# Two passes for the sample rows of a down product, and one shared accumulation for the last two blocks of a SwiGLU

### Which function is being tuned?

```python
D_MODEL, SEQ, DEC_BATCH, D_FF, EPS = 1024, 1024, 8, 2816, 1e-6

def rmsnorm(x, g):
    y = x * lax.rsqrt(jnp.mean(x * x, axis=-1, keepdims=True) + EPS)
    return y * g

def layer_tail(x, o_a, o_b, lp):
    o = jnp.concatenate([rmsnorm(o_a, lp['out_norm_a']), rmsnorm(o_b, lp['out_norm_b'])], axis=-1)
    x = x + o @ lp['w_out']
    h = rmsnorm(x, lp['norm2_g'])
    return x + (jax.nn.silu(h @ lp['w_gate']) * (h @ lp['w_up'])) @ lp['w_down']

y_prompt, y_sample = rmsnorm(xp, final_norm_g), rmsnorm(xs, final_norm_g)   # (1, 1024, 1024), (8, 1, 1024)
```

### What was edited?

In stage 5 the low part of the 8 sample rows is also written by VectorE, with one more 128x8 subtraction per block, right behind their high part (`act_high` is 8 columns wider). The sample tile's half is then two matmuls: one with the 16 columns high and low against the high weights, which yields 16 rows, and one of the 8 high columns against the low weights. Rows 8 to 15 of `x_all`'s sample tile, zeroed by GpSimd at the start, collect the low parts. The down products of blocks 20 and 21 accumulate in the same bank halves, six matmuls for a prompt half, so that each half is added once; the sample tile comes first. After the second prompt tile, four float32 matmuls against a piece of the identity join rows 0 to 7 and 8 to 15, and VectorE copies the sum back. The final scaling runs two tiles behind the adds, in nine output buffers, the sample tile fifth. One turn of the loop over blocks is written out.

```diff
@@ stage1_sync
+                if t == NT:
+                    sp.wait_ge(gate_raw, 1)
                 sp.dma_start(x_all[0:rows(t), t, :], x_dram(t)).then_inc(x_in[t], 16)
@@ stage1_pool
         chain.link(pool.memset(minus_half[:, :], -0.5))
+        chain.link(pool.memset(x_all[0:2 * NB, NT, :], 0.0))
@@ stage 5
-    y_out = [at(D * i, [D], regC) for i in range(2)]
+    act_high = [rounded("act_high0", [P, TOK + NB], "kT_space", 2 * TOK), rounded("act_high1", [P, TOK + NB], "v_all")]
+    DOWN = list(range(XT))
+    LAST = [NT] + list(range(NT))
+    FINAL = list(range(4)) + [NT] + list(range(4, NT))
+    y_out = [at(D * i, [D], hT_flat) for i in range(8)] + [at(0, [D], regC)]
@@ stage5_sync
-        for t in range(XT):
-            sp.wait_ge(y_normed, t + 1)
+        for k, t in enumerate(FINAL):
+            sp.wait_ge(y_normed, k + 1)
...
-            sp.dma_start(dst, y_out[t % 2][0:rows(t), :]).then_inc(y_stored[t % 2], 16)
+            sp.dma_start(dst, y_out[k][0:rows(t), :]).then_inc(y_stored[k % 2], 16)
@@ stage5_tensor
-            for t in range(XT):
-                n = rows(t)
-                ah, al = (a[s][:, P * t:P * t + n] for a in (act_high, act_low))
                 for half in range(2):
...
-                    pe.matmul(out, ah, wh, start=True, stop=False)
-                    pe.matmul(out, ah, wl, start=False, stop=False)
-                    pe.matmul(out, al, wh, start=False, stop=True).then_inc(y_ready, 1)
+        def down_tile(s, out, t, half, first, last):
+            n = rows(t)
+            cols = slice(512 * half, 512 * half + 512)
+            high, low = act_high[s][:, P * t:P * t + n], act_low[s][:, P * t:P * t + n]
+            wh, wl = w_high[s][2][:, 0, cols], w_low[s][2][:, 0, cols]
+            if t < NT:
+                pe.matmul(out[0:n, cols], high, wh, start=first, stop=False)
+                pe.matmul(out[0:n, cols], high, wl, start=False, stop=False)
+                return pe.matmul(out[0:n, cols], low, wh, start=False, stop=last)
+            both = act_high[s][:, P * t:P * t + 2 * n]
+            pe.matmul(out[0:2 * n, cols], both, wh, start=first, stop=False, skip_group_check=True)
+            return pe.matmul(out[0:n, cols], high, wl, start=False, stop=last, skip_group_check=True)
+
+        def down_last():
+            pe.wait_ge(act_high_ready, (NJ - 2) * 3 + 3)
+            pe.wait_ge(act_low_ready, (NJ - 2) * 3 + 3)
+            pe.wait_ge(wd_high, NJ - 1)
+            pe.wait_ge(wd_low, NJ - 1)
+            for p in range(2):
+                for half in range(2):
+                    pe.wait_ge(y_added, (NJ - 2) * YH + (2 * p + half - 3))
+                    down_tile(0, y_bank(0, p), LAST[p], half, True, False)
+            pe.wait_ge(act_high_ready, (NJ - 1) * 3 + 3)
+            pe.wait_ge(act_low_ready, (NJ - 1) * 3 + 3)
+            pe.wait_ge(wd_high, NJ)
+            pe.wait_ge(wd_low, NJ)
+            for p, t in enumerate(LAST):
+                for half in range(2):
+                    if p >= 2:
+                        pe.wait_ge(y_added, (NJ - 2) * YH + (2 * p + half - 3))
+                        down_tile(0, y_bank(0, p), t, half, True, False)
+                    down_tile(1, y_bank(0, p), t, half, False, True).then_inc(y_ready, 1)
+                if p == 2:
+                    join_sample()
+
+        def join_sample():
+            pe.wait_ge(y_added, (NJ - 2) * YH + 2)
+            for half in range(2):
+                cols = slice(512 * half, 512 * half + 512)
+                for part in range(2):
+                    ins = pe.matmul(bank[0][0:NB, cols], ident[0:2 * NB, NB * part:NB * part + NB],
+                                    x_all[0:2 * NB, NT, cols], start=(part == 0), stop=(part == 1))
+            ins.then_inc(gu_ready, 1)
...
-        with pe.Fori(0, (NJ - 2) // 2) as i:
+        with pe.Fori(0, (NJ - 4) // 2) as i:
...
-        down(NJ - 1, 1, False)
+        gate_up(NJ - 2, 0)
+        down(NJ - 3, 1, False)
+        gate_up(NJ - 1, 1)
+        down_last()
@@ stage5_vector
+                    if c == 3:
+                        cols = slice(TCH * 2, SEQ)
+                        sample = slice(SEQ, TOK)
+                        dve.tensor_tensor(act_high[s][:, TOK:TOK + NB], act_raw[s][:, sample],
+                                          act_high[s][:, sample].bitcast(F32), ALU.subtract)
                     dve.tensor_tensor(act_low[s][:, cols], act_raw[s][:, cols], act_high[s][:, cols].bitcast(F32), ALU.subtract)\
                        .then_inc(act_low_ready, 1)
...
+        def take_joined():
+            dve.wait_ge(gu_ready, NJ * 3 + 1)
+            dve.tensor_copy(x_all[0:NB, NT, :], bank[0][0:NB, :]).then_inc(silu_ready, 1)
...
-            if t >= 2:
-                dve.wait_ge(y_stored[t % 2], 16 * (t // 2))
...
-        for t in range(XT + 1):
-            if t < XT:
-                add_tile(NJ - 1, 1, t, False)
-            if t >= 1:
-                final_norm(t - 1)
+        for p in range(XT + 2):
+            if p < XT:
+                add_tile(NJ - 2, 0, p, order=LAST)
+            if p == 4:
+                take_joined()
+            if p >= 2:
+                final_norm(p - 2)
```

More of the change, by code:

```diff
@@ L2184, in build_program, with y_rows, y_bank @@
     act_low = [rounded(f"act_low{i}", [P, TOK], "kT_space", TOK * i) for i in (0, 1)]
-    act_high = [rounded("act_high0", [P, TOK], "kT_space", 2 * TOK), rounded("act_high1", [P, TOK], "v_all")]
-    y_out = [at(D * i, [D], regC) for i in range(2)]
+    act_high = [rounded("act_high0", [P, TOK + NB], "kT_space", 2 * TOK), rounded("act_high1", [P, TOK + NB], "v_all")]
[3 more added lines that the diff above has]
+    y_out = [at(D * i, [D], hT_flat) for i in range(8)] + [at(0, [D], regC)]
+    def y_rows(t):
+        return P if t < NT else 2 * NB
+    def y_bank(s, p):
+        return bank[2 + (s + p) % 2]
     sq_y = at(7168, [D])
@@ L2265, in down @@
             pe.wait_ge(wd_low, j + 1)
-            for t in range(XT):
-                n = rows(t)
-                ah, al = (a[s][:, P * t:P * t + n] for a in (act_high, act_low))
+            for p, t in enumerate(DOWN):
                 for half in range(2):
[L2270 to L2274, removed]
-                    pe.matmul(out, ah, wh, start=True, stop=False)
-                    pe.matmul(out, ah, wl, start=False, stop=False)
-                    pe.matmul(out, al, wh, start=False, stop=True).then_inc(y_ready, 1)
+                    if not (first and j == 0 and p < 2):
+                        pe.wait_ge(y_added, j * YH + (2 * p + half - 3))
+                    down_tile(s, y_bank(s, p), t, half, True, True).then_inc(y_ready, 1)
@@ L2333, in stage5_scalar @@
         step(NJ - 1, 1, last=True)
-        for t in range(XT):
+        for k, t in enumerate(FINAL):
             n = rows(t)
-            act.wait_ge(y_added, (NJ - 1) * YH + 2 * t + 2)
-            if t:
-                act.wait_ge(y_squared, t)
+            if t < NT:
+                act.wait_ge(y_added, (NJ - 2) * YH + 2 * t + 4)
+            else:
+                act.wait_ge(silu_ready, NJ * 3 + 1)
+            if k:
+                act.wait_ge(y_squared, k)
             act.activation(sq_y[0:n, :], x_all[0:n, t, :], ACT.Square, accum_out=ssf[0:n, t:t + 1]).then_inc(y_squared, 1)
@@ L2352, in stage5_pool @@
         low_down(NJ - 1, 1)
-        for t in range(XT):
+        for k, t in enumerate(FINAL):
             n = rows(t)
-            pool.wait_ge(y_squared, t + 1)
+            pool.wait_ge(y_squared, k + 1)
             inv_rms(pool, chain.link, ssf[0:n, t:t + 1], rf[0:n, t:t + 1], D).then_inc(y_inv, 1)
@@ L2367, in gate_mul, with add_tile, final_norm @@
                     dve.wait_ge(act_high_ready, j * 3 + c)
+                    if c == 3:
[3 more added lines that the diff above has]
+                                          act_high[s][:, sample].bitcast(F32), ALU.subtract)
                     dve.tensor_tensor(act_low[s][:, cols], act_raw[s][:, cols], act_high[s][:, cols].bitcast(F32), ALU.subtract)\
                        .then_inc(act_low_ready, 1)
-        def add_tile(j, s, t, first):
-            n = rows(t)
+        def add_tile(j, s, p, first=False, order=DOWN):
+            t = order[p]
+            n = y_rows(t)
             for half in range(2):
                 x = x_all[0:n, t, 512 * half:512 * half + 512]
-                dve.wait_ge(y_ready, j * YH + (2 * t + half + 1))
+                dve.wait_ge(y_ready, j * YH + (2 * p + half + 1))
                 if not first:
-                    dve.wait_ge(y_added, j * YH + (2 * t + half + 1 - YH))
-                dve.tensor_tensor(x, x, bank[2 + (s + t) % 2][0:n, 512 * half:512 * half + 512], ALU.add).then_inc(y_added, 1)
+                    dve.wait_ge(y_added, j * YH + (2 * p + half + 1 - YH))
+                dve.tensor_tensor(x, x, y_bank(s, p)[0:n, 512 * half:512 * half + 512], ALU.add).then_inc(y_added, 1)
+        def take_joined():
```

(27 more changed lines are left out.)

### What did one profiled run look like?

How to read it: one execution, slowest core, us unless ns; L and a number is a source line. 1 busy time by engine, 2 the same in 40 slices (tenths; PEclk the granted TensorE clock), 3 DMA queues, 4 the chain that set the end, 5 groups by cost and what they waited for, 6 DMA issues and landing times.

```text
span 1726.1 us, 26703 instructions
## 1 busy us (share of the span) xinstructions
PE 1615.5 (94%) x9869; PEld 1393.1 (81%) x9869; DVE 809.0 (47%) x1506; ACT 497.7 (29%) x1038; POOL 491.7 (28%) x491
## 2 busy tenths in 40 slices
PE   7999999897679899998999999999999999999995
PEld 7989998684357677675769999889998899889993
DVE  5673211422227899995353333443335333453337
ACT  6222222221106676675243111211111111211112
POOL 3462332513115444452121211221113111221112
PEclk9999999997878999999999999999999999999998
DMA  5130225217220000003101211112111211112102
GB/s 202 51 152 26 77 64 130 86 57 216 78 68 7 5 4 4 4 1 147 37 1 50 62 37 37 36 45 65 36 36 36 64 46 36 36 36 73 36 12 99
DMA packets 97896, 99.04 MB, mean 57 GB/s; under 512 B 6776, under 2 KB 83161, under 8 KB 97721
## 3 DMA queue, kind: packets, MB, share of 16 engines
q1 hardware_dynamic: 79706, 77.61, 14.9%
q0 software_dynamic: 4880, 12.96, 2.6%
q10 hardware_dynamic: 13232, 7.41, 1.5%
HBM read 90.81 MB, written 11.34 MB: 59 GB/s over the span
## 4 chain that ended last, share of the span: by engine, by line
PE 82%; DVE 8%; issue 3%; ACT 2%; DMA 2%; POOL 2%; ACTq 1%; POOLq 0%; DVEq 0%
PE bankpair L2248 10%; PE bankpair L2250 10%; PE bankpair L2249 10%; PE bankpair L2275 5%; PE bankpair L2276 5%; PE bankpair L2277 5%; PE bankpair L365 4%; PE bankpair L366 4%; PE bankpair L369 4%; PE bankpair L1008 3%; PE bankpair L1788 3%; PE bankpair L1868 2%; PE bankpair L1869 2%; PE bankpair L1870 2%; PE bankpair L1757 2%
## 5 line engine op out<-in xcount | busy, mean ns | idle before, releaser
L2248 PE MATMUL bankpair<-h2T_high,w_high 128*128 128x344 f32 x1056 | 337.6, 320 | 0.0
L2250 PE MATMUL bankpair<-h2T_high,w_low 128*128 128x344 f32 x1056 | 337.1, 319 | 0.0
L2249 PE MATMUL bankpair<-h2T_low,w_high 128*128 128x344 f32 x1056 | 337.0, 319 | 0.0
L2299 POOL TENSOR_TENSOR w_low<-work,w_high 128x1024 fp32r<-128x1024 f32 x44 | 105.2, 2412 | 566.8 <-ACT w_high L2294 566.6
L2378 DVE TENSOR_TENSOR x_all<-x_all,bankpair 128x512 f32<-128x512 f32 (+1 forms) x396 | 251.8, 681 | 1.6
L2364 DVE TENSOR_TENSOR kT_space<-kT_space,bankpair 128x344 f32<-128x344 f32 x66 | 33.8, 513 | 451.3 <-ACT kT_space L2312 451.3
L2312 ACT ACTIVATE kT_space<-bankpair 128x344 f32<-128x344 f32 x66 | 30.2, 458 | 624.2 <-PE bankpair L2250 624.2
L2248 PEld LDWEIGHTS bankpair<-h2T_high,w_high 128*128 128x128 f32 x1056 | 198.6, 188 | 2.9
L2249 PEld LDWEIGHTS bankpair<-h2T_low,w_high 128*128 128x128 f32 x1056 | 198.2, 188 | 0.8
L2250 PEld LDWEIGHTS bankpair<-h2T_high,w_low 128*128 128x128 f32 x1056 | 198.4, 188 | 0.0
L365 PE MATMUL bankpair<-win_high,h_high 128*128 128x256 f32 (+2 forms) x648 | 187.6, 290 | 0.4 <-POOL win_low L530 0.4
(11 more groups left out here) (313 smaller groups left out, 2805.6 us busy)
## 6 DMA issues: line engine op xcount, KB each, us to landing
work<-in_w_gate SPq DMA_DIRECT2D x22, 512.0 KB, 5.0
work<-in_w_up SPq DMA_DIRECT2D x22, 512.0 KB, 6.3
work<-in_w_down SPq DMA_DIRECT2D x22, 512.0 KB, 3.8
x_all<-in_x_prompt SPq DMA_DIRECT2D x15, 512.0 KB, 11.1
work<-in_w_in SPq DMA_DIRECT2D x7, 1024.0 KB, 5.3
work<-in_cache_kv_cmp SPq DMA_DIRECT2D x32, 128.0 KB, 3.1
work<-in_cache_kv_cmp POOLq DMA_DIRECT2D x32, 128.0 KB, 3.5
work<-in_cache_kv_slc POOLq DMA_DIRECT2D x32, 128.0 KB, 3.8
```

Source lines behind the costliest of these rows:

```text
L2248: pe.matmul(out, wh, high, start=(k == 0), stop=False)
L2249: pe.matmul(out, wh, low, start=False, stop=False)
L2250: ins = pe.matmul(out, wl, high, start=False, stop=(k == KD - 1))
L2299: pool.tensor_tensor(w_low[s][x], w_raw[s][x], w_high[s][x].bitcast(F32), ALU.subtract).then_inc(gu_low, 1)
```

### How fast was the old version?

| | before |
|---|---|
| median of 3 runs | 1729.6 us (1726.56 to 1730.88) |
| the profiled execution | 1727.93 us, its span 1726.1 us |
| TensorE busy with matmuls | 1615.5 us, 94% of the span |
| VectorE busy | 809.0 us, 47% |
| ScalarE / GpSimd busy | 497.7 us / 491.7 us |
| 1658.4 to 1681.4 us (gate and up of the last block) | PE busy 23.00 of 23.00 us |
| 1681.38 to 1694.0 us (down product of block 20) | PE busy 12.62 of 12.62 us, VectorE 11.73 us |
| 1694.0 to 1707.0 us | PE busy 10.96 of 13.00 us, VectorE 12.13 us |
| 1707.0 to 1726.0 us | PE busy 3.23 of 19.00 us, VectorE 11.04 us |

### What was expected?

TensorE was taken to bound the blocks and, in place of VectorE, the accumulation at the end. Blocks 7.4 us less plus end 2.6 us less make 10 us, from 1729.6 to 1719.5 us; range 1715 to 1724.

### What happened to the run time?

New time over old: 0.9957, so close to no change.

| | before | changed |
|---|---|---|
| median of 10 runs each | 1728.76 us | 1720.45 us |
| ratio of the changed kernel to the one before | | 0.9957, 95% interval 0.9941 to 0.9973 |
| span of the profiled execution | 1726.1 us | 1722.7 us |
| first L2250 (after: L2265) pass of stage 5, high by low of gate and up, starts | 926.3 us | 929.5 us |
| blocks: from there to the last such pass, in the gate and up of the last block | 754.9 us | 747.0 us |

The account below looks back on a forecast made before the run.

Parts of the forecast that it names:

- Blocks: Blocks 0 to 19 of stage 5: two dropped passes save 0.47 us each, wider gap costs 0.1; 7.4 us less.
- VectorE stops setting the end: End of stage 5: VectorE set it, done at 1718.9 us; with 18 adds gone TensorE sets it, to 1711 us.
- The wait for the last low weights: Last down product: TensorE runs 2.3 us from 1681.5, then waits for GpSimd's 2.4 us subtraction, until near 1686.7 us.
- The join: End of stage 5, on TensorE: four joining matmuls of about 0.5 us each.
- The last tile: Behind TensorE's end at 1711 us: add, square, inverse root and scaling take 4.5 us more, to 1715.3 us.
- The last store: Very end of the kernel: the store is 512 KB instead of 32 KB, about 1 us longer.
- The sum: Whole kernel: 7.4 us less in the blocks plus 2.6 us less at the end, 10 us less.
- the end's term: End of stage 5, behind the blocks: net 2.6 us less.

### Why the time came out as predicted, and where a step did not hold

**The main cause.** The kernel is 0.43% faster because each block's down product has two passes less on TensorE, which hardly rests in the blocks (busy 754.90 of 754.90 us before, 746.04 of 747.00 us changed). Before, a block takes 35.46 us; changed, 35.06 us, and from the start of the feed-forward to the last gate and up it is 747.0 instead of 754.9 us. With the two passes alone, the old end and the low parts of the sample rows left out of the result, the kernel took 1718.95 us (ratio 0.9936), blocks 747.0 us; with the three passes put back and the new end kept the blocks were 754.8 us. By stretches of time all of the gain is in the blocks, and the end gives back 1.4 us of it.

**By parts of the change.** The two passes need the join, which stands at the end, so the parts share out otherwise. The new end alone, with three sample passes and no join, took 1722.65 us (ratio 0.9969), and its feed-forward and end 3.4 us less than before. The two passes and their join on top of it bring 3.1 us more: 7.8 us less in the blocks, 4.7 us more at the end.

**Blocks: right.** The prediction took a pass at 0.23 us whatever its rows, 0.47 us a block, and gave 0.1 us back for the extra 128x8 subtraction that delays the first add. Measured: 0.40 us a block, the first add 0.08 us later. For the blocks 7.4 us were forecast, 7.9 us were measured.

**VectorE stops setting the end: right, but no gain.** Before, VectorE's adds and scalings ran to 1718.9 us while TensorE was done at 1711.8. Changed, 18 adds are gone, VectorE idles for TensorE, and what is taken from TensorE's end shortens the kernel's end: without the join 46.3 became 41.1 us, with the last weights early 42.0 us. The margin is thin: over 7.9 us near the end, from 1702.4 us, both engines were busy all the time, VectorE 7.88 us. How much more TensorE's end could shrink before VectorE sets it again is not shown.

**The wait for the last low weights: right in size, its consequence missed.** The prediction placed TensorE's restart 5.2 us behind the last gate and up, for the 2.4 us subtraction of GpSimd; from the first pass of the down product, at 1676.62 us, to the restart at 1681.86 us it took 5.2 us. What it did not count is the clock: after 2.8 us of rest the granted clock fell to its lower level of 1.2 GHz, and eight passes took 1.4 us too long. With those weights made early there was neither the rest nor the fall, and the end was 4.2 us shorter, the sum of the two.

**The join: the step that failed.** It was put at four matmuls of about 0.5 us, 2 us. The trace records eight passes for the four float32 matmuls, 3.65 us, 0.91 us each. The row that it was taken from, 624 ns as a mean for a 128x512 float32 matmul whose records overlap, stood for 48 records, and the program issues 24 such matmuls there; the row's 23.2 us of busy time are 0.97 us for each. So each matmul is two records, and the term had to be doubled. The passes behind the join ran at the lower clock for 1.5 us more. Without the join, the low parts of the sample rows left out, the end was 5.2 us shorter.

**The last tile: half right.** Add, square, root and scaling were put at 4.5 us; from the last pass's end at about 1710.5 us they took 5.1 us. GpSimd's first operation took 1.17 instead of 0.19 us, since the scaling of the tile ahead was running beside it; held back, that scaling let it take 0.19 us. The last store was to cost 1 us more for its 512 KB, for which it named no row. SyncE waited 2.1 us for it to land, 0.8 us longer than for the 32 KB before (1.3 us), but the program ends on SyncE's wait for TensorE's sequencer behind that, which was shorter by as much (4.1 instead of 4.9 us). From the last scaling to the end of the span it was 7.1 us in both kernels, so this term was nothing.

**The sum.** The end was to shrink by 2.6 us and grew by 1.4 us. The terms: join 1.7 us too small, slow passes 1.4 + 1.5 us and GpSimd 1.0 us not seen, 1.0 us of store too many and some 0.6 us the other way that are not shared out further, which makes 4.0 us. With 0.5 us more from the blocks and 4.0 us less at the end, the forecast gain of 10 us becomes the 6.5 us that the two traces show in stage 5, and the ratio's 7.4 us. The predicted time of 1719.5 us lay within 1 us of the measured 1720.45 us; the kernel before was 0.8 us faster in the longer series than in the three runs that the forecast started from, and the part ahead of stage 5 varies by more than the miss. That the time fits so well is in part luck, and it does not make the end's term right.

**Contention on the way.** The Trainium skill, "SBUF — State Buffer", "Who interferes with whom", says that a VectorE instruction with two SBUF inputs contends with a GpSimd instruction that reads SBUF, and that the port pair they share is an exclusive lock. The trace agrees: the scaling reads the tile and the norm's factors from SBUF, and GpSimd's operation ended at 1713.67 us, just behind the two scalings (1711.14 + 2.48 = 1713.62 us). Another such operation, on 8 rows, started at 1703.28 us, 0.35 us ahead of a scaling, and ended at 1704.95 us, again 0.05 us behind it. Adds, one input of which is in PSUM, ran beside the same operation at 0.19 us (from 1707.36 us, within the adds from 1707.21 to 1708.48 us).

### What carries over to other kernels?

A pass costs by its moving columns, so a tile of few rows is paid like a full one: stack its high and low parts into one stationary operand, and one pass of three is saved, two in every block and 0.40 us here. Count the sum of the two halves against that: joined by float32 matmuls at the end it cost 5.2 us, two thirds of what the passes had given. To take it out of TensorE's own critical stretch, or to leave it to VectorE, would be the next thing to try; no run here did. When an end changes from one engine to another, walk the new chain again to the very last instruction, with each new wait and with what a rest does to the clock behind it.

### What did the hardware show that was not expected?

- The granted clock fell after a rest of TensorE of 2.8 us, and also after the join, where TensorE was busy without a gap (3.70 of 3.70 us) with float32 matmuls whose stationary operand has 16 rows and 8 columns. Both falls showed as passes of 0.43 us instead of 0.23 us. A wait of 2.3 us in the kernel with the shared end alone had the same effect: the clock's mean over the 3.6 us from 1690.4 us, just behind it, was 0.54. In the kernel without the join the fall came later: the first five passes behind the rest still followed each other at 0.23 us.
- A float32 matmul with 512 moving columns is two records that start 0.43 us apart; four such matmuls took 3.65 us, 0.91 us each, where a pass on the rounded format takes 0.23 us.
- An operation of GpSimd on one value per partition took 1.17 us instead of 0.19 us while VectorE scaled a tile with both tensors in SBUF (0.79 us in one place of the kernel before, ending 0.06 us behind the scaling). One that began 0.35 us ahead of the scaling was held too, for 1.67 us in all.
- A 128x8 subtraction on VectorE shows 0.17 us in the records but pushed the work behind it by 0.08 us only.
